# A two-layer hybrid backbone step on 8 cores: zeros cleared by GpSimd, the gate logarithms apart, weighted keys ahead of weighted queries, and the matrix memory's output stage run into the merge

## The chip, the cores and the metric

The kernel runs on the eight cores of one Trainium2 chip. Every core runs the same program on its own tokens: two context sequences of 256 and one latent sequence of 1024, together T = 1536 tokens. The metric is the device time in microseconds of the slowest core. PE is TensorE, DVE is VectorE, ACT is ScalarE, POOL is GpSimd, SP is SyncE.

## The reference

Each of two layers norms its input, projects it once, sends the columns through three mixers (grouped-query attention, a bidirectional mLSTM matrix memory, a Fourier mixer), projects each mixer's output, merges them by sigmoid gates, projects again and adds a gated feed-forward block:

```python
h = _rmsnorm(x, norm1_g) * (1 + scale1) + shift1
z = h @ w_in
qa, ka, va, qm, km, vm, om, gm, fu, bg = jnp.split(z, ...)
...
attn = _attend(qa, keys, vals)
qk = jax.nn.silu(_short_conv(jnp.concatenate([qm, km], axis=-1), conv_w))
...
hm, st_f, st_b = _mlstm_bidir(qm, km, vm, gm, st_fw, st_bw)
hm = _rmsnorm(hm, m_norm_g.reshape(M_HEADS, M_DV)).reshape(B, T, M_WIDTH).astype(x.dtype)
hm = jax.nn.sigmoid(om) * hm
fo = _fourier(fu)
g_a, g_m, g_f = jnp.split(jax.nn.sigmoid(bg), 3, axis=-1)
merged = g_a * (attn @ w_pa) + g_m * (hm @ w_pm) + g_f * (fo @ w_pf)
x = x + gate1 * (merged @ w_out)
...
x = x + gate2 * ((jax.nn.silu(fg) * fv) @ w_ffn_out)
```

Inside the mLSTM, per chunk, the state is updated with keys weighted by `wk`, and read with queries weighted by `wi`.

## The kernel before

Tokens are cut into 12 tiles of 128, or 3 blocks (`nt`) of 512, taken in the order 1, 2, 0; the model width of 1024 is 8 chunks `k` of 128 rows. The program of each engine is written out by hand in one fixed order, and engines wait for each other by counting semaphores. So whatever stands ahead in an engine's program also delays what stands behind it. Weights go through four buffers `wb`, loaded by DMAs that GpSimd issues between its other work; a load that waits for a free buffer holds GpSimd's queue.

One layer has these stages (times of layer 0, us): qkv (71 to 203), attention (203 to 327), matrix memory `mcore` (327 to 395), its output stage `mpost` (395 to 413), merge (413 to 580), output projection, feed-forward (630 to 978). Layer 1 repeats them.

- **qkv.** `norm1(nt)` is eight steps: DVE multiplies a chunk of `xT` by the reciprocal norm into `ntmp` (L1643), ACT scales and shifts it into `hT` (L1361). For each token tile, PE projects q, k and v (`project`, L814), then does two of 24 extra groups (`extra`, L830: 6 of `Vm`, the mLSTM's v; 12 of the convolution's input `pre`; 6 of gates `gi`, `gf`), then transposes of earlier tiles. For each tile, ACT and DVE do `first` (L1374, L1661): Square, a reduction into `ssq`, Ln and Exp, three multiplications into `qkn`; GpSimd rotates the result. DVE runs the convolution of one of four chunks after tiles 4, 6, 8 and 10 (`CONV_T`), ACT its Silu after tiles 5, 7, 9 and 11 (`SILU_T`).
- **Attention.** 88 units; unit `u` is a score, ACT's Exp into `PT` and the product with V. `FILL_A` puts other PE groups into units: `u` (Fourier input projection), `ab`, `d256`, `d1k`, `ny` (Fourier transforms), `ada` (modulation of later stages; slab 4 at unit 17, read from a weight buffer), `tr` (transposes). `GATE_AT` puts the 18 pieces of the mLSTM's gate arithmetic into DVE's program by unit; piece 2 clears the tiles `asp`, `Asp`, `Agt`. ACT does the gates' Exp and Ln (L1463, L1465) behind unit 23.
- **mcore.** 12 steps, each with an earlier and a later tile. ACT makes `wk`, `W`, `wib`; GpSimd makes `qd` (queries by `wib`, L694) and `kw` (keys by `wk`, L704); PE updates the state from `kw` (L1109), and reads the old state with `qd` (L1144). Between these, PE computes the six output-gate groups (L1119) into banks 0 to 5.
- **mpost.** ACT squares the summed output, takes Ln and Exp of the mean squares, then six sigmoids of the output gates (L1542). DVE scales into `hmb` (L2012, one of three blocks each), PE transposes `hmb` (L1180) into banks 6 and 7, DVE multiplies by the sigmoid into `hmT` (L2006). Then a barrier "mpost" of PE, ACT and DVE; SP's reload of `xT` and GpSimd's loads of the output weights `wob` wait for it too.
- **merge.** 24 rounds `i` (8 column groups by 3 blocks). A round has three gate groups (24 matmuls, L1210) and three projections (4 + 2 + 2 matmuls, L1219, the second one from `hmT`), in the eight banks in rotation.

Of the kernel before, what the change touches and what calls it, by code (L numbers as in the profile page):

```python
# [14 lines left out]
T = 1536  # L15
# [35 lines left out]
STAGES = ["attn", "mpost"]  # L51
# [20 lines left out]
FILL_A = [(n, "u", n) for n in range(6)] + [  # L72
# [29 lines left out]
GATE_AT = {u: n for n, u in enumerate((9, 12, 14, 19, 29, 32, 34, 39, 42, 44, 49, 52, 54, 59, 62, 64, 69, 72))}  # L102
# [16 lines left out]
CONV_T = {4: [0], 6: [1], 8: [2], 10: [3]}  # L119
SILU_T = {5: [0], 7: [1], 9: [2], 11: [3]}  # L120
# [25 lines left out]
TR = T + 4  # L146
# [36 lines left out]
class Kernel:  # L183
# [55 lines left out]
    def memory(self, st):  # L239
# [1958 lines left out]
```

## Time and profile before

| | |
|---|---|
| median of 3 runs | 1894.65 us (1892.62 to 2078.11) |
| profiled execution | 1891.24 us, span 1889.6 us (core 7, the slowest; cores 1878.5 to 1889.6) |
| busy: PE, DVE, ACT, POOL | 89%, 42%, 37%, 19% of the span |
| chain that ended last | PE 70%, DVE 9%, ACT 8%, issue 6%, DMA 3%, POOL 3% |
| mean granted TensorE clock | 0.949 |

"Busy" counts the time in which an engine executes something. PEclk is the share of TensorE's full clock (2.4 GHz; the lower level is 1.2 GHz) that was granted in a stretch. In a timeline row the square bracket holds the engine's idle time ahead of the row and what ended it; consecutive instructions of one kind are one row with their count.

### The profile page before, as it was taken

What the parts mean: (1) busy time and instruction counts of PE and PEld (TensorE: products, weight loads), DVE (VectorE), ACT (ScalarE), POOL (GpSimd) and SP (SyncE); (2) the same over time, 40 slices, a digit from 0 to 9 for tenths busy, and PEclk for the clock granted to TensorE, in tenths of its full rate; (3) what the DMA queues carried; (4) which work ended last, traced back from release to release, by engine and by line L of the source; (5) the groups of instructions that cost most, each with busy time, mean ns of one, the idle gap of its engine ahead of it and who ended that gap; (6) DMA issues with size and microseconds to landing.
All of it is one profiled execution on the core that took longest, in us unless ns stands there. A gap on an engine that the chain in (4) does not pass through costs nothing.

```text
span 1889.6 us, 29587 instructions; the slowest of 8 cores (1878.5 to 1889.6 us)
## 1 busy us (share of the span) xinstructions
PE 1688.5 (89%) x10808; PEld 840.5 (44%) x10808; DVE 791.8 (42%) x1183; ACT 689.9 (37%) x1038; POOL 364.2 (19%) x411
## 2 busy tenths in 40 slices
PE   5488778879999999999987878876999999999999
PEld 4243335644444444444434334563444444444454
DVE  1566564654445422121136756655444451221111
ACT  3535568332224511111144456943222361111111
POOL 2164111631101010000005710254111101010000
PEclk9689898889999999999998889988999999999999
DMA  9920549667556053434453034663763705334461
GB/s 216 181 93 20 77 65 133 82 119 133 56 51 73 1 67 45 55 36 47 53 75 138 10 61 68 98 79 66 139 74 35 89 1 67 45 45 46 60 96 56
DMA packets 226108, 139.61 MB, mean 74 GB/s; under 512 B 103472, under 2 KB 209840, under 8 KB 225968
## 3 DMA queue, kind: packets, MB, share of 16 engines
q0 software_dynamic: 190000, 95.33, 41.9%
q1 hardware_dynamic: 35968, 42.38, 7.2%
q8 instruction: 91, 1.49, 0.3%
q14 instruction: 49, 0.40, 0.1%
HBM read 211.52 MB, written 21.50 MB: 123 GB/s over the span
## 4 chain that ended last, share of the span: by engine, by line
PE 70%; DVE 9%; ACT 8%; issue 6%; DMA 3%; POOL 3%; DVEq 0%; ACTq 0%; another core or an unknown queue 0%; SPq 0%; POOLq 0%
PE bank L1271 24%; PE bank L1210 13%; PE bank L1287 12%; PE bank L1219 4%; PE bank L1240 4%; ACT PT_u L1453 3%; DMA adab_u<-w_ada 2%; PE bank L923 2%; PE bank L937 1%; DVE cvb_u L1731 1%; PE bank L958 1%; DVE ntmp_u L1643 1%; PE bank L845 1%; PE bank L986 1%; DMA vcs_u<-cv 1%
## 5 line engine op out<-in xcount | busy, mean ns | idle before, releaser
L1271 PE MATMUL bank<-hT_u,wb_u 128*128 128x512 bf16 x2112 | 456.2, 379 | 0.0
L1271 PEld LDWEIGHTS bank<-hT_u,wb_u 128*128 128x128 bf16 x2112 | 206.5, 98 | 249.2 <-issue 0.8
L1210 PE MATMUL bank<-hT_u,wb_u 128*128 128x512 bf16 x1152 | 260.4, 383 | 3.8 <-DVEq L1593 3.8
L2063 DVE TENSOR_TENSOR hid_u<-bank,fsl_u 128x512 bf16<-128x512 f32 x132 | 90.9, 692 | 348.4 <-ACT fsl_u L1571 348.4
L1287 PE MATMUL bank<-hid_u,wb_u 128*128 128x512 bf16 x1056 | 235.4, 379 | 0.0
L1571 ACT ACTIVATE fsl_u<-bank 128x512 bf16<-128x512 f32 x132 | 78.7, 597 | 354.7 <-PE bank L1271 353.9
L1453 ACT ACTIVATE PT_u<-bank 128x1024 bf16<-128x1024 f32 x176 | 168.1, 1034 | 60.8 <-PE bank L923 59.9
L1551 ACT ACTIVATE sg_u<-bank 128x512 f32<-128x512 f32 x144 | 86.0, 597 | 259.5 <-PE bank L1210 259.5
L1210 PEld LDWEIGHTS bank<-hT_u,wb_u 128*128 128x128 bf16 x1152 | 113.5, 99 | 142.7 <-issue 9.5
L1287 PEld LDWEIGHTS bank<-hid_u,wb_u 128*128 128x128 bf16 x1056 | 103.3, 98 | 119.7
L614 POOL DMA_DIRECT2D wb_u<-w_f x44 | 38.6, 891 | 435.2 <-PE bank L1271 357.4
L2068 DVE SCALAR_TENSOR_TENSOR xT_u<-bank,modT_u,xT_u 128x512 f32<-128x512 f32 x48 | 36.0, 751 | 192.2 <-PE bank L1287 192.2
L1345 ACT ACTIVATE nsq_u<-xT_u 128x512 bf16<-128x512 f32 x96 | 59.1, 627 | 150.4 <-DVE xT_u L2068 91.5
L923 PE MATMUL bank<-qT_u,kT_u 64*128 64x512 bf16 (+1 forms) x384 | 73.5, 390 | 41.0 <-ACT PT_u L1453 23.4
L2033 DVE TENSOR_TENSOR mg_u<-bank,sg_u 128x512 f32<-128x512 f32 x48 | 33.2, 692 | 159.4 <-PE bank L1219 159.4
L1240 PE MATMUL bank<-mergedT_u,wob_u 128*128 128x512 bf16 x384 | 90.2, 379 | 0.1
L735 POOL DMA_DIRECT2D wb_u<-w_in x48 | 42.4, 895 | 247.1 <-PE bank L1210 238.6
L1643 DVE TENSOR_TENSOR ntmp_u<-xT_u,nrs_u 128x512 f32<-128x512 f32 x96 | 73.4, 785 | 38.7 <-ACT nrs_u L1354 31.7
L1361 ACT ACTIVATE hT_u<-ntmp_u,modT_u,modd_u 128x512 bf16<-128x512 f32 x96 | 75.3, 809 | 24.1 <-DVE ntmp_u L1643 24.1
L937 PE MATMUL bank<-Vaug_u,PT_u 128*128 128x65 bf16 x1408 | 76.7, 199 | 6.1 <-DVE atok_u L1792 4.7
L937 PEld LDWEIGHTS bank<-Vaug_u,PT_u 128*128 128x128 bf16 x1408 | 55.2, 100 | 53.1 <-issue 53.0
L618 POOL DMA_DIRECT2D wb_u<-w_f x16 | 21.5, 1342 | 264.0 <-PE bank L1271 154.2
(202 smaller groups left out, 2126.1 us busy)
## 6 DMA issues: line engine op xcount, KB each, us to landing
wb_u<-w_f POOLq DMA_DIRECT2D x44, 512.0 KB, 9.1
wb_u<-w_ada POOLq DMA_DIRECT2D x20, 1024.0 KB, 11.9
xs<-xT_u SPq DMA_DIRECT2D x6, 2048.0 KB, 22.0
wb_u<-w_in POOLq DMA_DIRECT2D x48, 256.0 KB, 6.0
xT_u<-xs SPq DMA_DIRECT2D x6, 2048.0 KB, 17.5
wb_u<-w_f POOLq DMA_DIRECT2D x16, 704.0 KB, 9.5
xtmp_u<-xin SPq DMA_DIRECT2D x12, 512.0 KB, 8.5
wb_u<-w_in POOLq DMA_DIRECT2D x6, 1024.0 KB, 37.3
```

Source lines behind the costliest of these rows:

```text
L923: mm = pe.matmul(banks[2 * (u % 2) + e][:, c * LB:(c + 1) * LB], lhsT=self.kT2[e * 64:e * 64 + 64, g, k0:k0 + 128], rhs=self.qT[e * 64:e * ...
L937: mm = pe.matmul(banks[4 + e][:, lt * 65:(lt + 1) * 65], lhsT=self.PT[u % 4][:, e, c * LB + lt * 128:c * LB + (lt + 1) * 128], rhs=self.Va ...
L1210: mm = pe.matmul(banks[(6 * i + gi) % 8][:], lhsT=gv[:, k, gi * 128:(gi + 1) * 128], rhs=self.hT[:, k, tok], start=(k == 0), stop=(k == 7))
L1219: mm = pe.matmul(banks[(6 * i + 3 + n) % 8][:], lhsT=wmat[:, k, j * 128:(j + 1) * 128], rhs=src[:, k, tok], start=(k == 0), stop=(k == nk ...
L1240: mm = pe.matmul(banks[g % 6][:], lhsT=wov[:, k, (j % 4) * 128:(j % 4 + 1) * 128], rhs=self.mergedT[:, k, nt * 512:(nt + 1) * 512], start= ...
L1271: mm = pe.matmul(banks[(2 * i + gv) % 8][:], lhsT=wv[:, k, c0:c0 + 128], rhs=self.hT[:, k, tok], start=(k == 0), stop=(k == 7))
L1287: mm = pe.matmul(banks[FBANK[g % 5]][:], lhsT=wv[:, k, :], rhs=self.hid[:, k, nt * 512:(nt + 1) * 512], start=(k == 0), stop=(k == 21))
L1453: act.activation(out=self.PT[u % 4][:].rearrange("p e x -> p (e x)"), in_=self.pairs[u % 2][:], func=AF.Exp, scale=0.125).then_inc(self.a_ ...
L1551: act.activation(out=self.sg[gi][:], in_=self.banks[(6 * i + gi) % 8][:], func=AF.Sigmoid).then_inc(self.m_sg, 1)
L1571: act.activation(out=self.fsl[i % 2][:], in_=self.banks[(2 * i) % 8][:], func=AF.Silu).then_inc(self.h_sl, 1)
L1643: dve.tensor_tensor(out=self.ntmp[k % 2][:], in0=self.xT[:, k, block * 512:(block + 1) * 512], in1=self.nrs[nt][:], op=ALU.mult).then_inc( ...
L2063: dve.tensor_tensor(out=self.hid[:, j, nt * 512:(nt + 1) * 512], in0=self.banks[(2 * i + 1) % 8][:], in1=self.fsl[i % 2][:], op=ALU.mult). ...
```

## The change

- The stage barrier "mpost" goes. PE's transposes of `hmb` move into `pe_merge`: blocks 0 and 1 (to banks 6 and 7) behind round 0's gate groups, block 2 (to bank 4) behind round 1's. The output gates come in the order block, half. ACT takes sigmoids 0 and 1 ahead of the squares, 2 to 4 behind them, then Ln and Exp, then sigmoid 5. SP and GpSimd wait for the last `hmT` instead of the barrier. The tiles `sg` have another place in memory.
- The three clears move from DVE's piece 2 to GpSimd (`pool_clear`), ahead of the load of `ada` slab 4, behind the last rotation and the last Silu. Piece 9 waits for them.
- The gates' Exp stands behind unit 26 and the Ln behind unit 29 (both behind 23 before); pieces 4 to 6 move from units 29, 32, 34 to 31, 33, 35.
- In GpSimd's `pool_mcore`, `kw` comes ahead of `qd`.
- `u` groups 0 and 1 move from attention's units 0 and 1 to the end of qkv, ahead of the last transposes; groups 2 to 5 move one unit earlier.
- `norm1` in qkv is spread: in layer 0 half of its second block stands behind `first(0)`, the other half behind `first(1)`, and the third block behind `first(2)`; in layer 1 the third block is halved behind `first(1)` and `first(2)`. PE's `k_transposes(0)` moves behind extras 0 and 1.
- The convolution of a chunk is cut in four parts over tiles 4 to 11, with two result tiles `cvb`, and with one dependent wait less.

The core of the diff:

```diff
-STAGES = ["attn", "mpost"]
+STAGES = ["attn"]
...
-FILL_A = [(n, "u", n) for n in range(6)] + [
+FILL_A = [(-1, "u", 0), (-1, "u", 1)] + [(n - 1, "u", n) for n in range(2, 6)] + [
...
-GATE_AT = {u: n for n, u in enumerate((9, 12, 14, 19, 29, 32, 34, 39, 42, 44, 49, 52, 54, 59, 62, 64, 69, 72))}
+GATE_AT = {u: n for n, u in enumerate((9, 12, 14, 19, 31, 33, 35, 39, 42, 44, 49, 52, 54, 59, 62, 64, 69, 72))}
...
-CONV_T = {4: [0], 6: [1], 8: [2], 10: [3]}
-SILU_T = {5: [0], 7: [1], 9: [2], 11: [3]}
+CONV_T = {4: [(0, 0), (0, 1)], 5: [(0, 2), (0, 3), (1, 0)], 6: [(1, 1), (1, 2)], 7: [(1, 3), (2, 0)], 8: [(2, 1), (2, 2)],
+          9: [(2, 3), (3, 0)], 10: [(3, 1), (3, 2)], 11: [(3, 3)]}
+SILU_T = {6: [0], 8: [1], 10: [2], 11: [3]}
...
             self.pool_qkv(pool, l)
+            self.pool_clear(pool, l)
             self.pool_ada(pool, l, 4)
...
-            pool.wait_ge(self.end_pe, BAR[l, "mpost"])
-            pool.wait_ge(self.end_act, BAR[l, "mpost"])
-            pool.wait_ge(self.end_dve, BAR[l, "mpost"])
+            pool.wait_ge(self.p_cp, 6 * (l + 1))
...
+        pool.wait_ge(self.q_kd, 14 * (l + 1))
+        pool.wait_ge(self.c_si, 4 * (l + 1))
...
+        pool.memset(self.asp[64:128, :], 0.0)
+        pool.memset(self.Asp[64:128, :], 0.0)
+        pool.memset(self.Agt[:], 0.0).then_inc(self.g_z, 1)
...
+        pe.wait_ge(self.e_ev, 24 * (l + 1))
+        self.pe_fill(pe, l, "u", 0)
+        self.pe_fill(pe, l, "u", 1)
         q_transposes(5)
         k_transposes(6)
...
+                    if i == 0:
+
+                        pe.wait_ge(self.p_sg, 6 * l + gi + 1)
+                    if i in (1, 2):
+
+                        pe.wait_ge(self.p_cp, 6 * l + (2, 4, 4, 6, 6, 6)[3 * i - 3 + gi])
...
                 if i == 0:
+                    self.pe_mpost(pe, l, 0, 6)
+                    self.pe_mpost(pe, l, 1, 7)
+                    pe.wait_ge(self.p_sg, 6 * l + 6)
+                if i == 1:
+
+                    pe.wait_ge(self.m_dv, 120 * l + 2)
+                    self.pe_mpost(pe, l, 2, 4)
...
+                    if n == 1 and i < 3:
+                        pe.wait_ge(self.p_cp, 6 * l + 2 * i + 2)
...
+        if l == 0:
+            self.act_norm1(act, l, 1, 0, 4)
...
-            if u == 23:
+            if u == 26:
...
+            if u == 29:
                 act.wait_ge(self.g_ln, 2 * l + 1)
...
-            dve.memset(self.asp[64:128, :], 0.0)
-            dve.memset(self.Asp[64:128, :], 0.0)
-            dve.memset(gi[:, T:TR], 0.0)
-            done(dve.memset(Agt[:], 0.0))
+            done(dve.memset(gi[:, T:TR], 0.0))
...
+        scaled(0)
+        scaled(1)
+        self.dve_gated(dve, l, 0, 6)
+        scaled(2)
+        self.dve_gated(dve, l, 1, 7)
...
+            if i == 1:
+                self.dve_gated(dve, l, 2, 4)
```

What this does to the instruction order is shown at three places.

DVE in the front of qkv of layer 0, before, from `first(0)` on (`ssq` and `qkn` belong to `first`, `ntmp` to the norm, `kT` to the copy of transposed keys):

```order
L1665 TENSOR_REDUCE ssq_u<-sqqk_u 128x12
L1673 TENSOR_TENSOR qkn_u<-bank,rsq_u 128x768
L1678 TENSOR_TENSOR qkn_u<-qkn_u,pv_u 128x512
L1679 TENSOR_TENSOR qkn_u<-qkn_u,pv_u 128x256
L1643 TENSOR_TENSOR ntmp_u<-xT_u,nrs_u 128x512 x8
L1658 COPY kT_u<-bank 128x4x256
```

The same place after the change:

```order
L1686 TENSOR_TENSOR ntmp_u<-xT_u,nrs_u 128x512 x4
L1708 TENSOR_REDUCE ssq_u<-sqqk_u 128x12
L1716 TENSOR_TENSOR qkn_u<-bank,rsq_u 128x768
L1721 TENSOR_TENSOR qkn_u<-qkn_u,pv_u 128x512
L1722 TENSOR_TENSOR qkn_u<-qkn_u,pv_u 128x256
L1686 TENSOR_TENSOR ntmp_u<-xT_u,nrs_u 128x512 x4
L1701 COPY kT_u<-bank 128x4x256
L1708 TENSOR_REDUCE ssq_u<-sqqk_u 128x12
L1716 TENSOR_TENSOR qkn_u<-bank,rsq_u 128x768
L1721 TENSOR_TENSOR qkn_u<-qkn_u,pv_u 128x512
L1722 TENSOR_TENSOR qkn_u<-qkn_u,pv_u 128x256
L1686 TENSOR_TENSOR ntmp_u<-xT_u,nrs_u 128x512 x8
```

The 16 multiplications of two blocks, which stood as eight ahead of `first(0)` and eight behind it, now stand as 4, 4 and 8 behind `first(0)`, `first(1)` and `first(2)`.

ACT at the end of the matrix memory of layer 0, before (`msq` is the square, `ms` the Ln and Exp, `sigT` the output gates' sigmoids, `sg` the merge's):

```order
L1520 CAST Cbf_u<-Cst_u 128x260
L1534 ACTIVATE msq_u<-hsum_u 128x1024 x3
L1536 ACTIVATE ms_u<-ms_u,pv_u 128x48
L1538 ACTIVATE ms_u<-ms_u 128x48
L1542 ACTIVATE sigT_u<-bank 128x512 x6
L1551 ACTIVATE sg_u<-bank 128x512 x72
```

And after:

```order
L1554 CAST Cbf_u<-Cst_u 128x260
L1573 ACTIVATE sigT_u<-bank 128x512 x2
L1565 ACTIVATE msq_u<-hsum_u 128x1024 x3
L1573 ACTIVATE sigT_u<-bank 128x512 x3
L1584 ACTIVATE ms_u<-ms_u,pv_u 128x48
L1586 ACTIVATE ms_u<-ms_u 128x48
L1573 ACTIVATE sigT_u<-bank 128x512
L1595 ACTIVATE sg_u<-bank 128x512 x72
```

The six sigmoids, one piece behind the Exp, are now split in 2, 3 and 1 around the squares and the Ln and Exp.

PE at the same place, before, from the last output-gate groups (L1119) over the transposes (L1180) into the merge's first rounds:

```order
L1119 MATMUL bank<-hT_u,wb_u 128x512 x32
L1180 MATMUL bank<-identb_u,hmb_u 128x128 x24
L1210 MATMUL bank<-hT_u,wb_u 128x512 x24
L1219 MATMUL bank<-attnT_u,wb_u 128x512 x4
L1219 MATMUL bank<-hmT_u,wb_u 128x512 x2
L1219 MATMUL bank<-foT_u,wb_u 128x512 x2
L1210 MATMUL bank<-hT_u,wb_u 128x512 x24
```

And after (L1134 output gates, L1228 the merge's gates, L1192 transposes, L1247 projections):

```order
L1134 MATMUL bank<-hT_u,wb_u 128x512 x32
L1228 MATMUL bank<-hT_u,wb_u 128x512 x24
L1192 MATMUL bank<-identb_u,hmb_u 128x128 x16
L1247 MATMUL bank<-attnT_u,wb_u 128x512 x4
L1247 MATMUL bank<-hmT_u,wb_u 128x512 x2
L1247 MATMUL bank<-foT_u,wb_u 128x512 x2
L1228 MATMUL bank<-hT_u,wb_u 128x512 x24
L1192 MATMUL bank<-identb_u,hmb_u 128x128 x8
```

The first 24 gate matmuls of the merge now stand ahead of the transposes, and the last 8 transposes behind round 1's gates.

## Rows read from the trace of the kernel before

**Rows 1.** The page: busy time of PE and its share of the span.

```profile
PE 1688.5 (89%) x10808; PEld 840.5 (44%) x10808; DVE 791.8 (42%) x1183; ACT 689.9 (37%) x1038; POOL 364.2 (19%) x411
```

**Rows 2.** PE's waits by releaser, whole span: us in total, times, longest.

```profile
PE bank L861 <- ACT pre_u L1412: 15.8, 4, 4.9
PE bank L1109 <- POOL kw_u L704: 13.8, 10, 1.9
```

**Rows 3.** Layer 0 stretches: length; busy PE, PEld, DVE, ACT, POOL; PEclk; DMA share; GB/s.

```profile
240.00:255.00 15.00, 11.32 (x120) 5.57 (x120) 5.66 (x9) 9.76 (x9) 0.88 (x1) 0.79 0.67 89
327.00:395.00 68.00, 57.48 (x842) 43.86 (x842) 39.97 (x92) 25.14 (x53) 41.06 (x60) 0.82 0.64 91
```

**Rows 4.** Timeline, front of qkv: start, us, engine, line, operation [idle before <- releaser].

```profile
85.50 9.61 DVE L1643 TENSOR_TENSOR ntmp_u<-xT_u,nrs_u 128x512 f32<-128x512 f32 x8
96.81 0.95 DVE L1665 TENSOR_REDUCE ssq_u<-sqqk_u 128x12 f32<-128x768 f32 x1 [1.10 <-ACT sqqk_u L1380]
99.63 0.69 DVE L1678 TENSOR_TENSOR qkn_u<-qkn_u,pv_u 128x512 f32<-128x512 f32 x1
...
99.29 6.53 PE L845 MATMUL bank<-wb_u,hT_u 128*128 128x256 bf16 x32 [9.95 <-ACT Vm_u L1397]
109.11 3.66 PE L845 MATMUL bank<-wb_u,hT_u 128*128 128x256 bf16 x32
```

**Rows 5.** Timeline, convolution and the end of qkv.

```profile
140.70 0.30 ACT L1388 ACTIVATE ssq_u<-ssq_u,pv_u 128x12 f32<-128x12 f32 x1 [7.35 <-DVE ssq_u L1665]
...
141.93 4.44 PE L861 MATMUL bank<-hT_u,wb_u 128*128 128x512 bf16 x12 [2.90 <-ACT pre_u L1412]
...
202.59 1.04 PE L923 MATMUL bank<-qT_u,kT_u 64*128 64x256 bf16 x8 [6.43 <-ACT qT_u L1443]
...
206.71 3.60 PE L958 MATMUL bank<-hT_u,wb_u 128*128 128x512 bf16 x8
```

**Rows 6.** Timeline, attention: a clear, the gates' exponential, PE's two waits.

```profile
238.06 1.34 DVE L1850 MEMSET Agt_u<- 64x1540 f32 x1 [0.27 <-issue]
...
240.20 0.94 PE L801 MATMUL bank<-scT_u,wb_u 128*128 128x2 bf16 x32 [3.53 <-DVE ABt_u L1779]
...
246.89 1.47 ACT L1463 ACTIVATE t_u<-t_u 64x1536 f32<-64x1536 f32 x1
...
251.08 0.39 PE L923 MATMUL bank<-qT_u,kT_u 64*128 64x512 bf16 x2 [3.20 <-ACT PT_u L1453]
```

**Rows 7.** GpSimd's groups by line, 327 to 395 us: busy, mean ns, idle before.

```profile
L694 POOL TENSOR_TENSOR qd_u<-qkmT_u,wib_u 128x256 bf16<-128x256 bf16 x20 | 14.3, 737 | 10.9 <-ACT wib_u L1505 10.9
L704 POOL TENSOR_TENSOR kw_u<-kmtok_u,wk_u 128x256 bf16<-128x256 bf16 x22 | 13.5, 633 | 17.0 <-ACT wk_u L1498 17.0
```

**Rows 8.** Timeline, from the output gates into the merge.

```profile
393.81 7.08 PE L1119 MATMUL bank<-hT_u,wb_u 128*128 128x512 bf16 x32
...
413.19 6.62 PE L1210 MATMUL bank<-hT_u,wb_u 128*128 128x512 bf16 x24 [1.88 <-DVEq L1593]
...
421.38 5.34 PE L1210 MATMUL bank<-hT_u,wb_u 128*128 128x512 bf16 x24
...
428.29 1.89 PE L1210 MATMUL bank<-hT_u,wb_u 128*128 128x512 bf16 x8
...
403.05 1.28 ACT L1542 ACT_TABLE_LOAD   x1
404.34 3.04 ACT L1542 ACTIVATE sigT_u<-bank 128x512 bf16<-128x512 f32 x6
...
403.13 2.36 DVE L2012 TENSOR_TENSOR hmb_u<-hsum_u,ms_u 128x1024 bf16<-128x1024 f32 x2 [0.87 <-ACT ms_u L1538]
407.50 1.41 DVE L2006 SCALAR_TENSOR_TENSOR hmT_u<-bank,pv_u,sigT_u 128x512 bf16<-128x512 bf16 x2 [2.01 <-ACT sigT_u L1542]
```

**Rows 9.** GpSimd's cast by line (whole span), and the page's loads of w_ada to landing.

```profile
L681 POOL CAST Asp_u<-Agt_u 64x1540 bf16<-64x1540 f32 x4 | 5.9, 1463 | 20.7 <-DVE Agt_u L1877 16.8 <-DVE Agt_u L1889 3.8
...
wb_u<-w_ada POOLq DMA_DIRECT2D x20, 1024.0 KB, 11.9
```

More of the change, by code:

```diff
@@ L273, in memory @@
             self.t1 = sb(ph, "t1", [64, TR], F32)
+            with contextlib.ExitStack() as sub:
+                self.cvb.append(sb(sub, "cvb1", [128, T], F32))
             self.Agt = sb(ph, "Agt", [64, TR], F32)
@@ L294, in memory @@
             self.wob = [sb(ph, "wob%d" % i, [128, 4096], BF16) for i in range(2)]
+            sb(ph, "above_output", [128, 1024], BF16)
+            self.sg = [sb(ph, "sg%d" % i, [128, 512], F32) for i in range(3)]
         with contextlib.ExitStack() as ph:
@@ L706, in pool_mcore @@
                 ins.then_inc(self.k_kw, 1)
+            if st["state_in"]:
+                pool.wait_ge(self.k_wi, IN0[NS] * l + IN0[i] + 1)
+                if i >= 2:
+                    pool.wait_ge(self.k_o, n - 1)
+                for d, t in enumerate(st["tiles"]):
+                    ins = pool.tensor_tensor(out=self.qd[b][:, d, :, :], in0=self.qkmT[:, 0:2, t * 128:(t + 1) * 128],
+                                             in1=self.wib[b][:, d, :, :], op=ALU.mult)
+                ins.then_inc(self.k_q, 1)
             if i >= 1 and STEPS[i - 1]["second"]:
@@ L895, in pe_qkv @@
                 project(t + 1)
+            for e in range(EXT_T[t - 1] if t else 0, EXT_T[t]):
+                extra(e)
             if t == 0:
@@ L899, in pe_qkv @@
                 k_transposes(0)
-            for e in range(EXT_T[t - 1] if t else 0, EXT_T[t]):
-                extra(e)
             if t >= 2 and t % 2 == 0:
@@ L1431, in act_qkv @@
                 first(t + 1)
-            for e in range(EXT_T[t - 1] if t else 0, EXT_T[t]):
+            for n, e in enumerate(range(EXT_T[t - 1] if t else 0, EXT_T[t])):
                 extra(e)
+                if t == 0 and l == 0:
+                    self.act_norm1(act, l, 1, 4 + 2 * n, 6 + 2 * n)
+                elif t == 1 and l == 0:
+                    self.act_norm1(act, l, 2, 4 * n, 4 * n + 4)
+                elif t < 2:
+                    self.act_norm1(act, l, 2, 4 * t + 2 * n, 4 * t + 2 * n + 2)
             if t >= 2 and t % 2 == 0:
@@ L1437, in act_qkv @@
                 act.wait_ge(self.c_cv, 4 * l + c + 1)
-                act.activation(out=self.qkmT[:, c, :], in_=self.cvb[:], func=AF.Silu).then_inc(self.c_si, 1)
+                act.activation(out=self.qkmT[:, c, :], in_=self.cvb[c % 2][:], func=AF.Silu).then_inc(self.c_si, 1)
         self.act_qT(act, l, 5)
@@ L1538, in act_mpost @@
         act.activation(out=self.ms[:], in_=self.ms[:], func=AF.Exp, scale=-0.5).then_inc(self.p_rt, 1)
-        for n in range(6):
-            c, nt = n // 3, n % 3
-            act.wait_ge(self.p_om, 6 * l + n + 1)
-            act.activation(out=self.sigT[:, c, nt * 512:(nt + 1) * 512], in_=self.banks[n][:], func=AF.Sigmoid).then_inc(
-                self.p_sg, 1)
+        sigmoid(5)
     def act_merge(self, act, l):
@@ L1644, in dve_scale, with dve_norm1 @@
                           op=ALU.mult).then_inc(self.n_tm, 1)
-    def dve_norm1(self, dve, l, nt):
-        for k in range(8):
+    def dve_norm1(self, dve, l, nt, k0=0, k1=8):
+        for k in range(k0, k1):
             self.dve_scale(dve, 2 * l, nt, k)
@@ L1997, in dve_mpost, with scaled @@
         dve.wait_ge(self.p_rt, l + 1)
[L1999 to L2009 removed]
+        def scaled(b):
             if b >= 2:
```

278 lines of the change are left out of this document (143 added, 135 removed).

## The prediction

> **What bounds the kernel now.** I read the busy shares first: PE works for 1688.5 of the 1889.6 us span [rows 1], so at most some 200 us can come from idle time, and a further part from matmuls that run at a low granted clock. Next, PE's waits by releaser: of those that the change touches, the two in [rows 2] are waits for ScalarE's copies of the convolution's input (15.8) and for GpSimd's weighted keys `kw` (13.8). They come in both layers alike, so half of each is a layer's. Then the stretches: from 240 to 255 us the granted clock is 0.79, in the matrix memory (327 to 395) 0.82 [rows 3]. A mean of 0.82 is a mixture of the levels 1.2 and 2.4 GHz: PE waits, and the matmuls behind the wait run at the lower one. Last, the timeline at each place that is edited. The reader is to see that a wait costs twice: its own length, and slow matmuls after it.
>
> **1. First norm spread out (front of qkv).** Before, eight `ntmp` multiplications of the last block stand as one piece of 9.61 us on VectorE [rows 4], 1.2 each, and behind them `first(1)`. PE's second pair of `v` groups (extras 2 and 3) then waits 9.95 for ScalarE's copy of an earlier `Vm`, and runs its 32 matmuls in 6.53; the next pair takes 3.66 at 109.11 [rows 4]. Spreading takes no work away. VectorE still owes, from the end of `first(0)` (8 multiplications earlier than now, 85.5 − 8 × 0.69 = 80.0), 16 multiplications and two `first` (the rows from 96.81 to 99.63 show one: about 3.9 on VectorE with ScalarE's answers between, near 5 with the Square ahead of it). At 0.69 each, the length of the same-sized multiplication at 99.63, the block is ready at 80 + 11 + 10 = 101; at 1.2 each at 80 + 19.2 + 10 = 109.2, and near 110 with ScalarE's scaling behind it. Extra 4, which is the first to read that block, starts at 109.11 now. So the 9.95 does not go; its place moves, and the earlier extras gain nothing since PE must stop for this block. Bounds per layer: a gain of 2 (quick multiplications, some of the wait used) and a loss of 5 (late block and a slow clock behind it, 6.53 − 3.66 = 2.9). I take **+3**, since the row has the slow multiplications beside GpSimd's rotary work.
>
> **2. Convolution in parts.** ScalarE waits 7.35 at 140.70 for a reduction queued on VectorE behind one whole convolution chunk; its copy of `pre` comes after that, and PE waits 2.90 at 141.93 [rows 5]. With parts of at most two or three instructions between two `first`, that wait is cut to a part's length. VectorE's sum of work is unchanged, so it stays close behind PE: I take half of the 15.8 of [rows 2] per layer, 7.9, as the most that these waits give, plus a little of the tail (before, the last Silu waits for a whole chunk behind the last tile but one; after, one instruction of that chunk is left behind the last tile). The second `cvb` takes a wait on the Silu away. Bounds −9 (all, and a tail 1 earlier) and −2 (the first wait only); I take **−5**.
>
> **3. Two Fourier projections (u0, u1) moved into the tail.** PE waits 6.43 for the last `qT` at 202.59 [rows 5]; two groups of 8 matmuls fit there. Now u0 takes 3.60 at 206.71 [rows 5], just behind that wait; eight warm ones take 5.34 / 3 = 1.78 [rows 8]. So the two are worth 3.6 to 5.4. If part 2 shortens this wait, less is hidden. Bounds −6 and −2; I take **−4**. Their copies move to VectorE's attention start, where it waits for the same `qT` anyway.
>
> **4. Zeros on GpSimd, logarithms apart (attention).** VectorE's three clears, 1.34 each [rows 6], end at 239.4, and PE waits 3.53 at 240.20 for a copy queued behind them. Exp and Ln of the gates, back to back on ScalarE from 246.89, hold PE 3.20 at 251.08 [rows 6]. The stretch 240 to 255 has 11.32 busy at a clock of 0.79 [rows 3]; at full clock that is 8.9, so 2.4 more. After the change VectorE keeps one tiny clear; the Exp (behind unit 26) and the Ln (behind unit 29) each stand where PE has a Fourier group to do (24, 27, 30 in the fill table), 1.5 us of ScalarE against about 1.8 of PE. Sum 3.53 + 3.20 + 2.4 = 9.1. Bounds −10.5 and −6 (one of the two stays by half); I take **−9**. The GpSimd side: three clears ahead of two weight loads. GpSimd's nearest row on that shape, a cast that also reads, is 1.46 [rows 9], so 4.4 in all, and they wait for the last Silu, done just ahead of the 202.59 of [rows 5] now and at about 197 with part 2. The load of `ada` slab 4 is then issued at about 202 and lands 11.9 later by the median [rows 9], near 214. Its reader is unit 17, now at 240.2 − 3.5 (that very wait), some 7 earlier by parts 1 to 4: about 229. Some 15 us of cover, so nothing is charged.
>
> **5. Weighted keys ahead of weighted queries.** On GpSimd a pair of `qd` takes 2 × 0.74 = 1.5 and sits idle 10.9 for `wib` in layer 0; `kw`, 2 × 0.63, needs an earlier result and stands behind [rows 7]. PE's update waits for `kw` 13.8 in all, 6.9 a layer [rows 2]. Moved ahead, `kw` is ready before PE asks. `qd` comes 1.3 later, but where it waited for `wib` it loses nothing. Lower clock goes with the waits: 57.48 busy at 0.82 is 47.1 at full clock [rows 3], 10.3 in excess, of which I expect a few back. GpSimd's work, 1.5 + 1.3 and at times a sum or a load, is under the present 5 us per step (some 60 us, 12 steps). Bounds −3 (a wait for `qd` takes half back) and −13 (all waits and half the excess); near the waits' own size I take **−7**.
>
> **6. Output stage inside the merge.** Now PE ends the last output-gate groups at 393.81 + 7.08 = 400.9, waits for `hmb`, transposes, waits again, crosses the barrier and starts the merge at 413.19, slow: two of its rounds end at 428.29 [rows 8]. After: the merge's first gates (24 matmuls, 5.34) start at 400.9 and end at 406.2. Meanwhile ScalarE does sigmoids 0 and 1 ahead of the squares (they wait for nothing by then), 2 to 4 behind them, and pays two table loads more per layer, 1.28 each [rows 8]; one of the two lies in its idle time, the other delays the Exp and with it `hmb` from 403.13 to about 404.6. Two `hmb` of 1.18 end at 406.9; PE's transposes follow to 407.5, the attention projection 0.9, while VectorE's `hmT` (1.41) ends at 408.4; the two projections end at 409.3. The second round needs bank 7, free after a third `hmb` and another 1.45: 411.1, when PE has its first group done. Gates to 414.6, the third transposes 0.6, projections 1.7: 416.9 against 428.29, so −11.4. Cover is thin only at 407 to 411; each us that ScalarE or VectorE is late there is lost one for one. SP's reload of `xT` and GpSimd's loads of `wob` now wait for the last `hmT` (some 416.7) and not for the barrier at 413: 3.5 later, for a use behind 22 more rounds of 6.9 each. Bounds −13.5 (layer 1 starts still slower) and −9 (two and a half late); I take **−11.5**.
> On the table loads the Trainium skill ("ScalarE: Activation LUTs", Rules for kernel authors and What ACT_TABLE_LOAD costs) says to finish all work of one table set before the next, and puts a switch at about 1283 ns of load and 1380 ns of drain. The trace agrees on the first number; no drain shows in the 1.28 from the load at 403.05 to the sigmoid at 404.34. By the page's sum this part gave about 1.4 to 2.8 less.
>
> **Sum.** 3 − 5 − 4 − 9 − 7 − 11.5 = −33.5 a layer, −67 in all. The profiled execution took 1891.24 (span 1889.6): 1824. The median of the runs shown, 1894.65, is 3.4 above it and rests on three; I say **1825**.
>
> **Rivals.**
> - *qkv gives nothing* (parts 1 to 3 sum to +1, not −6: VectorE is the bound there, its work only moved): 1825 + 14 = 1839. For it: VectorE owes the same, and part 1 loses. Against: the 2.90 and 6.43 are plain queueing. Chance 0.17.
> - *The matrix memory gives nothing*: `qd`, now later, holds PE in the place of `kw`: 1825 + 14 = 1839. For it: `wib` comes last of ScalarE's three results. Against: PE needs `qd` last in a step. 0.11. Both together: 1853; 0.04.
> - *Switching tables costs a drain too*, so `hmb` is 2.8 later and every us counts: 1825 + 5.6 = 1831. This kernel's rows show no such gap. 0.05. The page named above is the one that would have it so.
> - *Slower than before*: GpSimd's clears are slow and the loads queued behind them hold PE at units 17 and 24. It starts to cost beyond 15 us of cover, 4.4 + 15 = 19.4, or 6.5 a clear; to undo 33.5 a layer a clear must take some 18. The nearest row is 1.46. Then 1895 or more; 0.03.
>
> My forecast has 0.60, and 1808 to 1840 as its own range. All bounds at their best give −54 a layer (1783), all at their worst +5 − 2 − 2 − 6 − 3 − 9 = −17 (1857); neither is likely, and the range 1795 to 1856 leaves out less than 2 in 10. About 2%, 38 us, is what can be told from no change: faster by more (under 1857) has 0.85, within 0.12, slower 0.03.
>
> **What would show it.** Part 1: a PE wait of several us ahead of extra 4 (or in its place) with a slow group behind it. Part 2: no 7 us wait of ScalarE for the reduction. Part 3: two u groups ahead of the first score. Part 4: no wait for `ABt` at unit 17 and under 1 us at units 26 to 29. Part 5: no `kw` among PE's waits, and a shorter 327 to 395 stretch. Part 6: the merge's gates directly behind the output gates, and under 2 us of waits in its first two rounds. What would make it wrong: a new wait for `qd`, for `ada`, or for bank 7.

## The result and the profile after

The changed kernel took 1831.93 us in the median (1829.11 to 1958.7, 4 runs), beside 1893.63 for the kernel before (4 runs); the ratio is 0.9671 with a 95% interval of 0.9649 to 0.9693, so faster. The forecast was 1825, in a range of 1795 to 1856. Ratios leave out executions in which one die ran at a lower clock; medians and their ranges do not.

The slowest of eight cores is a noisy figure: in the profiled execution the cores took 1808.2 to 1829.0 us, and which core is last changes from run to run. For sums of a few us the text therefore also uses the **core mean**: the mean of the eight spans, over the runs that the ratio uses. It is 1884.5 before and 1819.6 after, 64.9 less. Between runs of one kernel it moves by 1 to 6 us, and the kernel before, run again beside each group of experiments, gave 1884.5, 1885.1, 1885.4 and 1887.5. So a difference of 1 to 3 us between two kernels is hardly told from none by it.

The page of the changed kernel: PE's busy time, and further down the groups of table loads and clears by line (busy, mean ns, idle before). PE's busy time here is 20 under the 1688.5 of [rows 1], but 140 of this core's 10808 matmuls are missing from its record. On the six cores with all of them it is 1675.0 in the mean, against 1688.3 before: 13 less for the same work. The mean granted clock, over all cores, rose from 0.947 to 0.961, so fewer matmuls ran at the low level.

```profile
PE 1668.6 (91%) x10668; PEld 838.4 (46%) x10808; DVE 781.2 (43%) x1177; ACT 687.9 (38%) x1038; POOL 366.3 (20%) x417
```

```profile
L1573 ACT ACT_TABLE_LOAD x4 | 5.1, 1283 | 3.6 <-PE bank L1134 3.5
L683 POOL MEMSET Asp_u<- 64x1540 bf16 x2 | 2.8, 1377 | 0.0
```

PE's waits after the change, by releaser (us in total, times, longest). Of [rows 2], the waits for `pre` fell from 15.8 to 4.5 and those for `kw` from 13.8 to 2.0; but waits for VectorE in the matrix memory (`hsum`, `W`), small before, are 14.0 now, 4.2 stand in front of the two moved Fourier groups (`gf`), and 18.0 are waits for the norm (`hT`): 9.7 for the second block and 2.5 for the third in layer 0, 5.8 for the third in layer 1.

```profile
PE bank L856 <- ACT hT_u L1388: 18.0, 3, 9.7
...
PE bank L1151 <- DVE hsum_u L2034: 7.7, 8, 1.1
PE bank L1107 <- DVE W_u L1998: 6.3, 6, 1.4
PE bank L872 <- ACT pre_u L1439: 4.5, 2, 3.1
PE bank L999 <- ACT gf_u L1428: 4.2, 2, 2.1
...
PE bank L1124 <- POOL kw_u L708: 2.0, 2, 1.5
```

Where the time went, by stage: the first matmul of a stage to that of the next, in the profiled execution, mean of the eight cores, in us. "Memory" is mcore with mpost before, and mcore alone up to the merge's first gates after.

| | qkv | attention | memory | merge |
|---|---|---|---|---|
| before, layer 0 / 1 | 130.5 / 130.6 | 125.9 / 122.3 | 81.8 / 79.2 | 167.6 / 168.0 |
| after, layer 0 / 1 | 123.2 / 120.8 | 114.6 / 111.3 | 69.2 / 65.7 | 170.3 / 168.1 |

Both layers gain 7 to 10 in qkv, about 11 in attention and 13 in the memory. The merge of layer 0 is 2.7 longer. The output projection and the feed-forward block stay within 0.5 of before.

Stretches of layer 0 after the change that answer to [rows 3]; the first is the middle of attention, the second the matrix memory. The granted clock of the first rose from 0.79 to 1.00; that of the second stayed near its 0.82.

```profile
230.00:245.00 15.00, 13.70 (x159) 7.07 (x158) 6.80 (x11) 13.72 (x15) 0.00 (x0) 1.00 0.24 37
308.00:372.40 64.40, 53.48 (x807) 40.95 (x808) 40.53 (x87) 26.39 (x50) 39.64 (x59) 0.83 0.55 68
```

The front of qkv, PE (to hold against [rows 4]): the wait of 9.95 did not go. It stands ahead of the same two extras, 9.73 long, and ends now with the norm of the second block; a second one of 2.50 stands in front of the third block.

```profile
96.15 6.28 PE L856 MATMUL bank<-wb_u,hT_u 128*128 128x256 bf16 x32 [9.73 <-ACT hT_u L1388]
108.38 5.31 PE L856 MATMUL bank<-wb_u,hT_u 128*128 128x256 bf16 x32 [2.50 <-ACT hT_u L1388]
```

PE from the output gates into the merge (to hold against [rows 8]). The merge's gates start directly behind the output gates, at 379.35, and the third round's gates, which end the first two rounds, start at 395.27: 15.9 us, where the working had 400.9 to 416.9, and before it was 400.9 to 428.29. The last two rows are ScalarE's Ln and the table load ahead of it.

```profile
379.35 5.34 PE L1228 MATMUL bank<-hT_u,wb_u 128*128 128x512 bf16 x24
384.53 0.61 PE L1192 MATMUL bank<-identb_u,hmb_u 128*128 128x128 bf16 x8
385.48 0.61 PE L1192 MATMUL bank<-identb_u,hmb_u 128*128 128x128 bf16 x8 [0.34 <-DVE hmb_u L2063]
...
395.27 5.34 PE L1228 MATMUL bank<-hT_u,wb_u 128*128 128x512 bf16 x23
...
380.91 1.28 ACT L1584 ACT_TABLE_LOAD   x1
382.20 0.33 ACT L1584 ACTIVATE ms_u<-ms_u,pv_u 128x48 f32<-128x48 f32 x1
```

### The profile page after: what moved, and what is told of

Read it like the earlier page. It is cut to its first block, busy times and chain, and to the rows that moved or that the text cites. A ratio compares the mean times of both kernels' runs of the same rounds, so it can differ in the third digit from the quotient of the medians.

```text
span 1829.0 us, 29439 instructions; the slowest of 8 cores (1808.2 to 1829.0 us)
## 1 busy us (share of the span) xinstructions
PE 1668.6 (91%) x10668; PEld 838.4 (46%) x10808; DVE 781.2 (43%) x1177; ACT 687.9 (38%) x1038; POOL 366.3 (20%) x417
## 4 chain that ended last, share of the span: by engine, by line
PE 71%; DVE 10%; ACT 7%; issue 6%; DMA 3%; another core or an unknown queue 1%; POOL 0%; DVEq 0%; ACTq 0%; SPq 0%; POOLq 0%
PE bank L1299 25%; PE bank L1315 12%; PE bank L1228 12%; PE bank L1247 4%; PE bank L1268 4%; ACT PT_u L1486 3%; PE bank L950 2%; DMA xtmp_u<-xin 2%; PE bank L936 1%; PE bank L999 1%; DMA wb_u<-w_in 1%; DVE ntmp_u L1686 1%; DVE ssq_u L1708 1%; PE bank L803 1%; DMA vcs_u<-cv 1%
## 5 line engine op out<-in xcount | busy, mean ns | idle before, releaser
L1228 PE MATMUL bank<-hT_u,wb_u 128*128 128x512 bf16 x1130 | 256.5, 381 | 5.1 <-DVE mergedT_u L2110 3.1
L1486 ACT ACTIVATE PT_u<-bank 128x1024 bf16<-128x1024 f32 x176 | 168.1, 1032 | 37.0 <-PE bank L936 35.8
L1228 PEld LDWEIGHTS bank<-hT_u,wb_u 128*128 128x128 bf16 x1152 | 112.7, 98 | 142.0 <-issue 8.1
L950 PE MATMUL bank<-Vaug_u,PT_u 128*128 128x65 bf16 x1408 | 76.4, 199 | 10.3 <-DVE atok_u L1854 8.9
```

The costliest lines, as they stand in the source:

```text
L950: mm = pe.matmul(banks[4 + e][:, lt * 65:(lt + 1) * 65], lhsT=self.PT[u % 4][:, e, c * LB + lt * 128:c * LB + (lt + 1) * 128], rhs=self.Va ...
L1228: mm = pe.matmul(banks[(6 * i + gi) % 8][:], lhsT=gv[:, k, gi * 128:(gi + 1) * 128], rhs=self.hT[:, k, tok], start=(k == 0), stop=(k == 7))
L1486: act.activation(out=self.PT[u % 4][:].rearrange("p e x -> p (e x)"), in_=self.pairs[u % 2][:], func=AF.Exp, scale=0.125).then_inc(self.a_ ...
```

## The experiments

Eleven kernels start from the changed one, most with a single part undone; that of experiment 6 starts from the kernel before. The core mean stands beside each ratio, with its difference to the 1819.6 of the changed kernel.

**1. GpSimd's weighted queries first again.**

```diff
+            if st["state_in"]:
+                pool.wait_ge(self.k_wi, IN0[NS] * l + IN0[i] + 1)
...
             if st["state_out"]:
                 pool.wait_ge(self.k_wk, n + 1)
...
-            if st["state_in"]:
-                pool.wait_ge(self.k_wi, IN0[NS] * l + IN0[i] + 1)
...
```

> The changed kernel with one part undone: in GpSimd's matrix-memory program the weighted queries stand ahead of the weighted keys again. As predicted (the order is worth 7 us a layer): 14 slower than the changed kernel, near 1846. Rival, from the trace of the changed kernel (PE's waits for `kw` are gone, but waits for VectorE's `W` and `hsum` stand in their place, since `kw` and `qd` in one go run beside VectorE's decay `Ctmp` and stretch it from 0.71 to 0.99 us on average): within 4 us of 1832, and the mean of `Ctmp` back near 0.7.

Ratio 0.9675 (0.9652 to 0.9699), core mean 1822.5, +2.9. By the core mean the new order is worth some 1.5 us a layer; the two ratios do not tell that from nothing, but they exclude 7. PE's waits in this run (its slowest core): the 17.0 for `kw` are back, and those for `hsum` have all but gone, `W` of VectorE with them. One wait stood in the place of the other.

```profile
PE bank L1124 <- POOL kw_u L717: 17.0, 12, 2.6
...
PE bank L1151 <- DVE hsum_u L2034: 0.6, 3, 0.2
```

VectorE's decay `Ctmp` by line (busy, mean ns), first in this run, then in the changed kernel:

```profile
L1990 DVE TENSOR_TENSOR Ctmp_u<-Cst_u,wib_u 128x260 f32<-128x260 f32 x18 | 12.8, 712 | 4.5 <-ACT wib_u L1539 3.4
```

```profile
L1990 DVE TENSOR_TENSOR Ctmp_u<-Cst_u,wib_u 128x260 f32<-128x260 f32 x18 | 15.7, 871 | 4.8 <-ACT wib_u L1539 3.9
```

The timeline of the changed kernel shows how: one decay takes 1.95 while GpSimd runs `kw` and `qd` without a gap from 348.43 to 350.90, and 0.43 a step later. The product `W`, which stands behind it, is late, and PE waits 1.38.

```profile
349.25 1.95 DVE L1990 TENSOR_TENSOR Ctmp_u<-Cst_u,wib_u 128x260 f32<-128x260 f32 x1 [0.51 <-ACT wib_u L1539]
351.12 1.21 DVE L1998 TENSOR_TENSOR W_u<-bank,W_u 128x1024 bf16<-128x1024 f32 x1
...
354.28 0.43 DVE L1990 TENSOR_TENSOR Ctmp_u<-Cst_u,wib_u 128x260 f32<-128x260 f32 x1
...
348.43 1.23 POOL L708 TENSOR_TENSOR kw_u<-kmtok_u,wk_u 128x256 bf16<-128x256 bf16 x2
349.60 1.30 POOL L717 TENSOR_TENSOR qd_u<-qkmT_u,wib_u 128x256 bf16<-128x256 bf16 x2
...
352.48 0.40 PE L1107 MATMUL bank<-qkmT_u 64*128 64x128 bf16 x8 [1.38 <-DVE W_u L1998]
```

The Trainium skill ("SBUF — State Buffer", Who interferes with whom) says that a VectorE instruction with two inputs in SBUF contends with a GpSimd instruction that reads SBUF. These rows agree: the decay has two such inputs, and it ends 0.3 after GpSimd's pair. The product reads PSUM and SBUF and keeps its 1.2.

**2. The decay behind the product.** VectorE's order in a step becomes product, finish of the step before, decay, state.

```diff
-        decay(0)
         for i in range(NS):
             product(i)
             if i >= 1:
                 finish(i - 1)
+            decay(i)
             state(i)
-            if i + 1 < NS:
-                decay(i + 1)
```

> The changed kernel with one addition: in VectorE's matrix-memory program the decay of a step stands behind the step's product and the finish of the step before, not ahead of the product. If the stretched decay ahead of the product is what took the gain of the new GpSimd order: PE's waits for `W` (4.8 in layer 0) go, and the matrix memory gets 3 to 6 us shorter a layer, 1820 to 1826. If PE waits for `W` because ScalarE is late with it: no change, 1830 to 1834.

Ratio 0.9624 (0.9601 to 0.9647), core mean 1814.6, −5.0. PE's waits for `W` from VectorE are gone and those for `hsum` are 2.5, but a new one has come:

```profile
PE bank L812 <- DVE Cst_u L2012: 6.8, 7, 2.8
...
PE bank L1151 <- DVE hsum_u L2034: 2.5, 5, 0.9
...
PE bank L1124 <- POOL kw_u L708: 2.0, 2, 1.5
```

The mean decay is still 761 ns there. The product no longer waits behind it, so it was the place of the decay that made PE wait for `W`, and a late ScalarE is out. But the update of the state `Cst` still stands behind the decay, and later than before. PE's modulation groups (L812) write into the bank that this update reads, and now they wait for it: 6.8 us, where the changed kernel and experiments 1 and 3 have no such wait. So in the place of 14.0 of waits for `hsum` and `W` there are 9.3 for `hsum` and `Cst`, and the memory is 1.5 and 0.8 us shorter in the two layers (67.7 and 64.9), not the 3 to 6 expected. The rest of the 5.0 does not show in the memory's stages, and is not shown to be the edit's work.

**3. GpSimd's old order with the late decay.** Both edits above together.

> The late decay with GpSimd's weighted queries ahead of the weighted keys, as before the change. If the new order of GpSimd is worth its waits for `kw` once the decay is out of the way of the product: 6 to 14 us slower than the late decay with the new order, 1831 to 1840, with 15 us or more of PE waits for `kw`. If the order is worth nothing either way: 1823 to 1828.

Ratio 0.9658 (0.9642 to 0.9675), core mean 1819.7: 5.1 above the late decay with the new order. PE waits for `kw` 17.2. There is no wait for `hsum` or `Cst` in this run, so the new order trades 17.2 for 11.3 of waits (`kw` 2.0, `hsum` 2.5, `Cst` 6.8). It is worth about a third of the 14 forecast. That it is worth more with the late decay than without (5.1 against 2.9 for two layers) is within what the core mean moves between runs.

**4. Convolution chunks whole again.**

```diff
-CONV_T = {4: [(0, 0), (0, 1)], 5: [(0, 2), (0, 3), (1, 0)], 6: [(1, 1), (1, 2)], 7: [(1, 3), (2, 0)], 8: [(2, 1), (2, 2)],
-          9: [(2, 3), (3, 0)], 10: [(3, 1), (3, 2)], 11: [(3, 3)]}
-SILU_T = {6: [0], 8: [1], 10: [2], 11: [3]}
+CONV_T = {4: [(0, p) for p in range(4)], 6: [(1, p) for p in range(4)], 8: [(2, p) for p in range(4)], 10: [(3, p) for p in range(4)]}
+SILU_T = {5: [0], 7: [1], 9: [2], 11: [3]}
```

> The changed kernel with each convolution chunk run whole again, after tiles 4, 6, 8 and 10, and its Silu after tiles 5, 7, 9 and 11 (the two result tiles stay). As predicted (5 us a layer): 10 slower, 1842. Rival, from the two traces (from the end of extra 4 to the first score layer 0 takes 79.4 now, 89.8 before, with two Fourier groups more inside): the part is worth 10 or more a layer: 1852 or more, with ScalarE's 7 us waits for the reduction and PE's waits of 3 to 5 for `pre` back.

Ratio 0.9769 (0.9739 to 0.9799), core mean 1840.1, +20.5: 10 us a layer, twice the forecast. qkv takes 132.2 and 129.2 in the two layers (mean of the cores), against 123.2 and 120.8. ScalarE around the second chunk, and PE's wait behind it:

```profile
140.83 0.30 ACT L1414 ACTIVATE ssq_u<-ssq_u,pv_u 128x12 f32<-128x12 f32 x1 [6.83 <-DVE ssq_u L1707]
...
142.41 1.28 ACT L1470 ACT_TABLE_LOAD   x1
143.71 1.49 ACT L1470 ACTIVATE qkmT_u<-cvb_u 128x1536 bf16<-128x1536 f32 x1
...
147.02 1.28 ACT L1414 ACT_TABLE_LOAD   x1 [0.87 <-DVE ssq_u L1707]
...
162.55 0.30 ACT L1414 ACTIVATE ssq_u<-ssq_u,pv_u 128x12 f32<-128x12 f32 x1 [9.35 <-DVE ssq_u L1707]
...
163.77 1.01 PE L871 MATMUL bank<-hT_u,wb_u 128*128 128x512 bf16 x2 [4.94 <-ACT pre_u L1438]
...
189.58 5.30 PE L862 MATMUL bank<-hT_u,wgf_u 128*64 128x512 bf16 x16 [3.06 <-ACT gi_u L1427]
```

Two things are mixed here: the chunk in one piece, and the Silu one tile earlier, which comes just when ScalarE is behind from its wait of 6.83. That Silu needs a table load before it, and the next Ln another one.

**5. Chunks whole, but the Silu late.** As in experiment 4, but with the changed kernel's `SILU_T`.

> The changed kernel with whole convolution chunks after tiles 4, 6, 8 and 10, but the Silu after tiles 6, 8, 10 and 11 as in the changed kernel. If it is the chunk in one piece on VectorE that costs (ScalarE's 7 and 9 us waits for the reduction behind it): as with whole chunks and early Silu, 1847 to 1852. If it is the Silu and its table load ahead of ScalarE's copies: near 1832.

Ratio 0.9692 (0.9677 to 0.9706), core mean 1824.0: 16.1 of the 20.5 are back. The long waits of ScalarE for the reduction remain (6.82 and 8.00 us), and so do two of PE's for `pre`. What went is the work behind them: the Silu at 149.35 stands just ahead of an idle stretch, and the table load back to the Ln stands at its end, once the reduction has come.

```profile
141.06 0.30 ACT L1414 ACTIVATE ssq_u<-ssq_u,pv_u 128x12 f32<-128x12 f32 x1 [6.82 <-DVE ssq_u L1707]
...
148.06 1.28 ACT L1470 ACT_TABLE_LOAD   x1
149.35 1.48 ACT L1470 ACTIVATE qkmT_u<-cvb_u 128x1536 bf16<-128x1536 f32 x1
...
160.08 1.28 ACT L1414 ACT_TABLE_LOAD   x1 [8.00 <-DVE ssq_u L1707]
...
162.60 6.24 PE L871 MATMUL bank<-hT_u,wb_u 128*128 128x512 bf16 x16 [4.89 <-ACT pre_u L1438]
```

The Silu's place also changes ScalarE's work: the last two Silus then follow each other without an Ln between, which saves two table loads a layer. In both layers together the loads back to the Ln (L1414) go from 6 to 4. Silu's loads go from 8 in experiment 4 to 6 here:

```profile
L1470 ACT ACT_TABLE_LOAD x8 | 10.3, 1283 | 4.8 <-DVE cvb_u L1781 4.7
```

```profile
L1470 ACT ACT_TABLE_LOAD x6 | 7.7, 1283 | 0.1
```

So, in this order of undoing, cutting the chunks is worth 4.4 in two layers, and the Silu's place, with the second result tile, the rest; how much of that rest is the four loads and how much the place was not separated, and cut chunks with the early Silu were not run. That the chunk in one piece costs most is out.

**6. The late Silu alone, in the kernel before.** One line of the kernel before, with its one `cvb`.

```diff
-SILU_T = {5: [0], 7: [1], 9: [2], 11: [3]}
+SILU_T = {6: [0], 8: [1], 10: [2], 11: [3]}
```

> The kernel before with one line changed: the convolution's Silu after tiles 6, 8, 10 and 11 and not 5, 7, 9 and 11 (one result tile, chunks whole). If the Silu's place on ScalarE alone is what most of part 2 was worth (16 us in the mean of the cores between the two runs with whole chunks): 8 to 16 faster than before, 1878 to 1886. If it needs the second result tile (with one, VectorE's next chunk waits for the late Silu): no faster, 1890 to 1900.

Ratio 0.9994 (0.9984 to 1.0005): nothing. VectorE's waits in the convolution's part of layer 0 fit the second theory: the next chunk waits for the Silu that still reads the only `cvb`. The kernel before has no such wait there.

```profile
DVE cvb_u L1728 <- ACT qkmT_u L1438: 6.1, 3, 2.8
```

The late Silu alone is worth nothing, though the four table loads are saved here too. The second tile without it was not run against the kernel before; experiment 4, which has it, takes no less in qkv than the kernel before (132.2 and 129.2 against 130.5 and 130.6).

**7. The output stage apart again**, with its barrier, all six sigmoids behind the Exp, and the third block's transposes ahead of the merge.

```diff
...
+            self.pe_mpost(pe, l)
+            self.pe_stage_end(pe, BAR[l, "mpost"])
             self.pe_merge(pe, l)
...
```

> The changed kernel with the output stage of the matrix memory ahead of the merge again, with its barrier, and all sigmoids behind the Exp. As predicted (11.5 us a layer): 23 slower, 1855. If the two additional table loads cost as much as the barrier did, or the clock gives the gain back later: under 10 slower, below 1842.

Ratio 0.9777 (0.9754 to 0.98), core mean 1842.3, +22.7, or 11.4 a layer. By stages the memory with its output stage is 12.4 and 12.6 longer in the two layers, and the merge of layer 0 is 2.6 shorter (167.7).

**8. The norm in blocks again.** Norm blocks where they stood before the change, in both layers, and `k_transposes(0)` with them.

> The changed kernel with the norm of qkv in blocks again (two blocks ahead of `first(0)` in layer 0, the third right behind it in both layers; the transposes of the cached keys ahead of extras 0 and 1). As predicted (the spread costs 3 us a layer): 6 faster, 1826. Rival: the spread gains, since PE's first projections and extras come earlier: 2 to 8 slower than 1832. By the traces, layer 0 lost 2.3 and layer 1 won 0.6 up to the end of extra 4: then 1830.

Ratio 0.9652 (0.9636 to 0.9668), core mean 1818.0, −1.6. By stages qkv is 2.4 shorter in layer 0 (120.8) and 0.8 longer in layer 1 (121.6): the spread costs in the one and gains in the other. The difference to the changed kernel's ratio lies inside the two intervals; the stages are the better witness, and that for layer 0 alone: the qkv of layer 1 varies from 119.3 to 120.8 among runs that share its order.

**9. Fourier groups u0 and u1 back in attention.**

```diff
-FILL_A = [(-1, "u", 0), (-1, "u", 1)] + [(n - 1, "u", n) for n in range(2, 6)] + [
+FILL_A = [(n, "u", n) for n in range(6)] + [
```

> The changed kernel with Fourier groups u0 and u1 in attention's units 0 and 1 again (and the others one unit later). As predicted (4 us a layer): 8 slower, 1840. Rival: with the convolution's tail shorter, the two groups only fill what is not idle any more, and the part is worth nothing: 1832 within 3.

Two runs, which give no interval: 1833.97 and 1834.96, core mean 1824.1, +4.5, or 2.2 a layer. On the slowest core the rival's range holds; the core mean and the wait speak for a small worth. PE's wait for the last `qT` is back, at 5.59:

```profile
193.11 1.03 PE L933 MATMUL bank<-qT_u,kT_u 64*128 64x256 bf16 x8 [5.59 <-ACT qT_u L1475]
```

**10. Zeros on VectorE again.** The three clears in piece 2, nothing on GpSimd.

> The changed kernel with the three clears on VectorE at unit 14 again. As predicted (a wait of 3.5 us and about 1.2 of slow clock a layer): 9 slower, 1841. Rival: the wait at unit 17 falls on work that has slack now: 1832 within 3.

Ratio 0.9702 (0.9676 to 0.9729), core mean 1826.8, +7.2. The interval overlaps that of the changed kernel and holds both theories; the stages decide: attention is 3.9 and 3.8 longer in the two layers. PE's waits: the one at unit 17 is back in both, which is nearly all of it.

```profile
PE bank L811 <- DVE ABt_u L1840: 7.1, 2, 3.5
```

**11. Exp and Ln both behind unit 23 again.**

> The changed kernel with Exp and Ln of the gates both behind unit 23 and the gate pieces at 29, 32, 34 again. As predicted (a wait of 3.2 us and about 1.2 of slow clock a layer): 9 slower, 1841. Rival: ScalarE's work is unchanged and units behind are bound by it, so the place of the two does not matter: 1832 within 3.

Ratio 0.9691 (0.967 to 0.9713), core mean 1825.1, +5.5. The ratio lies nearer to the rival than to the forecast, but attention is 3.7 and 3.2 longer, and PE's longest wait for ScalarE's `PT` between 200 and 300 us is 3.5, where the changed kernel has 0.4.

**12. A version that beats both.** The changed kernel with the late decay, and with the norm in blocks in layer 0 alone.

> The changed kernel with VectorE's decay behind product and finish (as in the run of the late decay) and, in layer 0 alone, the norm of qkv in blocks as before the change. If the two gains are apart, as the stages show (late decay 1.5 and 0.8 us in the two matrix memories and less slow clock, in the mean of the cores 5 together; blocks in layer 0 2.4): 7 us under the changed kernel, 1822 to 1826. If they meet the same slack: no better than the late decay alone, 1825.

Ratio 0.9617 (0.9601 to 0.9633), core mean 1812.2, −7.4; the four runs of the ratio took 1819.84 to 1824.0. It is faster than the changed kernel. Against the late decay alone (1814.6) the second edit shows 2.4 in the core mean, as the stages of experiment 8 said, though the intervals of the two ratios overlap.

## Why the prediction came out as it did

The seven undone parts add up to 61.7 in the core mean (2.9 + 20.5 + 22.7 − 1.6 + 4.5 + 7.2 + 5.5), the whole change to 64.9, and the forecast to 67. So within the noise the parts add up, and the total is close. But that is luck: two parts lie outside their own bounds, on opposite sides, and errors of both signs cancelled. Per layer, in us:

| part | forecast | bounds | measured (half of the difference) |
|---|---|---|---|
| 1 norm spread | +3 | −2 to +5 | +0.8 (layer 0 +2.4, layer 1 −0.8) |
| 2 convolution | −5 | −9 to −2 | −10.3 |
| 3 u0 and u1 | −4 | −6 to −2 | −2.2 |
| 4 zeros and logarithms | −9 | −10.5 to −6 | −6.4 |
| 5 keys first | −7 | −13 to −3 | −1.5 |
| 6 output stage in the merge | −11.5 | −13.5 to −9 | −11.4 |

- **Part 6** went as worked out in its first two rounds: 15.9 us for them, 0.34 of waiting. The loads cost 1283 ns each and the Ln stands 1.29 behind its load's start. The Trainium skill ("ScalarE: Activation LUTs", What ACT_TABLE_LOAD costs) adds a drain of about 1380 ns to the load at every switch to another table set. No drain shows in these rows, so that rival did not enter. One term was put at nothing: SP's later reload of `xT` was counted only for its own late use. It goes with a wait in the merge of layer 0 (last section): by stages the part gave 9.8 in layer 0 and 12.6 in layer 1, and that their mean comes so near to 11.5 is in part luck.
- **Part 5** failed. The step was that with `kw` moved ahead its waits are time given back, and `qd` "loses nothing". The waits did go (13.8 to 2.0), but I looked for the next limit on GpSimd's sum of work and at a wait for `qd`, and it came from VectorE: `kw` and `qd` in one go lie across the decay, the decay stands ahead of the product, and PE waits for the product: 14.0 of waits for `W` and `hsum` in the place of those for `kw`. The rival "the matrix memory gives nothing" had the size nearly right and the mechanism wrong (PE's wait for `qd` is 0.2). Experiments 1 to 3 show the exchange; the late decay is a partial remedy, since the wait for `Cst` takes the place of the wait for `W`.
- **Part 2** was mis-sized, and its mechanism was only half named. The working counted PE's waits for `pre` and a tail. PE's waits did fall, from 9.8 to 2.3 in layer 0. But the step "that wait is cut to a part's length" did not hold for ScalarE: its waits for the reduction in layer 0's convolution are 23.7 in sum (longest 6.42) where they were 26.9 (longest 9.35). The working held the second `cvb` for a small thing, and did not price the Silu's move from a tile where ScalarE is late to one where it is about to wait, nor the table loads saved. Experiments 4 to 6 put 4.4 of the 20.5 on the cut and 16.1 on the Silu's place, which the second tile makes possible. It also left out the slow matmuls behind each wait, which parts 1 and 4 had counted: 16 take 5.30 at 189.58 in experiment 4, where 24 take 5.34 at the full clock [rows 8]. The rival that qkv gives nothing was wrong by the largest amount.
- **Part 1**: in layer 0 the wait did not go, as forecast, but it did not move either: it stands ahead of the same extras, and the expected wait ahead of extra 4 came on top (9.73 and 2.50 in the place of 9.95). In layer 1 the wait is 5.80, where it was 9.30, and the spread is no loss; I had carried layer 0's reading over.
- **Parts 3 and 4** had the right waits. In part 3 the wait for `qT` went. Without the move attention is 2.8 and 3.7 longer, and qkv of layer 0 is 0.7 shorter, where the moved groups wait 2.1 for ScalarE's copies of `gf`; the sum had no such wait. Why the groups cost attention less than the 3.6 to 5.4 of the working was not followed. In part 4 the two waits went, and the edits are worth 3.6 and 2.8 a layer by the core mean, 3.9 and 3.5 by attention's length, where the waits alone were 3.53 and 3.20. So the 2.4 of slow clock is the term that was too large: at most 0.7 of it shows.
- **The rival on the other side** did not come near: a clear on GpSimd takes 1.38, its estimate was 1.46, and the slab's reader at unit 17 found its weights there.

## What to carry to other kernels

When a wait for engine A is removed by reordering A, look at what the new order runs beside: an instruction of another engine may be stretched (here a decay from 0.43 to 1.95 us), and then it matters what is queued behind it. Look also at what a transfer that starts later will run beside. Price the move of an instruction by the state of its engine at both places (late, or about to wait), not by its length alone; here the move of a Silu of 1.5 us, with the table loads it saves, was worth 8 us a layer. And a second buffer that lets such a move happen is part of its price: without it the move gave nothing.

## What the runs showed that was not expected

The cores of one execution spread more after the change than before (by 17.9 to 24.7 us in three executions, against 10.1 to 20.9), and the order of the cores is not the same from run to run. Some of it lies in single waits that one core has and another has not. In the merge of layer 0, ahead of the seventh round, six of the eight cores of the changed kernel wait once, 1.6 to 3.3 us, and on two of them the 24 matmuls behind the wait take 6.8 and not 5.34. Four of the six end with the DMA of that round's gate weights, as on core 3 (first row). On the slowest core, 2 (second row), the profile names VectorE's `mergedT`, but the count that this round waits for was reached by 419.2, and the last of the weights landed at 425.93, just ahead of the start.

```profile
426.56 5.34 PE L1228 MATMUL bank<-hT_u,wb_u 128*128 128x512 bf16 x24 [3.32 <-DMA wb_u<-w_in]
```

```profile
426.17 6.84 PE L1228 MATMUL bank<-hT_u,wb_u 128*128 128x512 bf16 x24 [3.12 <-DVE mergedT_u L2110]
```

The loads show why they are late. On core 2 they are issued from 401.15 on, 22 us into the merge, and before the change 21 us into it. But SP's reload of `xT`, which started with the merge before, now waits for the last `hmT`: it is issued from 395.67 on and has landed at 423.90, so it runs across these loads. Median us from issue to landing on core 2, after the change (both transfers) and before it (the loads alone):

```profile
xT_u<-xs SPq DMA_DIRECT2D x3, 2048.0 KB, 19.1
wb_u<-w_in POOLq DMA_DIRECT2D x3, 256.0 KB, 22.1
```

```profile
wb_u<-w_in POOLq DMA_DIRECT2D x3, 256.0 KB, 5.6
```

No core has this wait in the kernel before, nor in experiment 7, where the reload waits for the barrier again; in every other run that starts from the changed kernel four to six cores have it. So the later reload, or something else that experiment 7 puts back with it, starts it; the earlier reload alone was not run.
